# Reordered VectorE and ScalarE work, four banks for the norm's sums, and buffers 128 bytes lower in a two-block model on one core

## The edit

In both layers of the first block: VectorE takes the probabilities, the decayed keys, the states and the normed output ahead of the lower parts of the weights that they stood behind, and the last gated pair ahead of the last lower parts of the attention stage; ScalarE loads its table of logarithms, and makes the last branch's upper parts, ahead of the roundings of a step. The norm's four sums take four banks (6, 7, 4, 5) instead of 6 and 7 in turn. One unused column tile (NLAM) and its instruction go, two small tiles share one allocation, and the start of the buffers behind them moves down by 128 bytes, to the same place modulo 1 KB as the weight slots at the bottom of memory.

```diff
--- before.py
+++ after.py
@@ -334,9 +334,11 @@
 
         V, C = held("V", NVEC), held("C", NCONST)
         MOD, AMOD, GPOST = held("MOD", DEPTH * 3 * KT, 2), held("AMOD", DEPTH * KT, 2), held("GPOST", DEPTH * KT, 2)
-        NLAM, PLAM, LT = held("NLAM", KT), held("PLAM", KT), held("LT", 2, KT)
-        STAT, SELT, R2C = held("STAT", 2, 8), held("SELT", 4), held("R2C", 2)
-        o = at + (LINE - at) % (2 * LINE)
+        PLAM, LT, STAT = held("PLAM", KT), held("LT", 2, KT), held("STAT", 2, 8)
+        small_ = held("SMALL", 8)
+        SELT, R2C = small_[:, 0:4], small_[:, 4:6]
+
+        o = at + (-LINE - at) % KB_
 
         def kb(n):
             return o + n * KB_
@@ -1003,7 +1005,7 @@
 
                 def output_sums():
                     for h in range(GH):
-                        bank = take(6 + h % 2, "N", l, h)
+                        bank = take((6, 7, 4, 5)[h], "N", l, h)
                         pe.wait_ge(og_ready, n.next(og_ready))
                         mm(bank[:, 0:w], ones[:, 0:P], EX[:, 2 * (h % 2) + h // 2, 0:w], start=True, stop=True).then_inc(og_sum, 1)
 
@@ -1470,6 +1472,10 @@
                 for f in range(32):
                     b, i = f // 12, f % 12
                     k = k0 + f
+                    if f == 26:
+                        tables(LN_EXP)
+                    if f == 29:
+                        upper_branch(2)
                     hi_upto(k + lead + more(l, f))
                     if f == 0:
                         upper_branch(0)
@@ -1489,17 +1495,14 @@
                     if f == 13:
                         upper_branch(1)
                     if f == 26:
-                        tables(LN_EXP)
                         for h in range(GH):
                             b_, count = where["N", l, h]
                             act.wait_ge(og_sum, 4 * l + h + 1)
                             A(EX[:, 2 * (h % 2) + h // 2, 0:w], BANK[b_][:, 0:w], ACT.Ln, bias=EPS, scale=1.0 / GDV).then_inc(bank_free[b_], 1)
-                        for h in (2, 3):
+                        for h in range(GH):
                             taken_out("N", l, h)
                         A(EX[:, :, 0:w], EX[:, :, 0:w], ACT.Exp, scale=-0.5).then_inc(og_rstd, 1)
                         tables(EXP_TANH)
-                    if f == 30:
-                        upper_branch(2)
                     if i < 8:
                         act.wait_ge(halves_done, k + 1)
                         if b == 1:
@@ -1934,7 +1937,6 @@
             lam = V[:, VEC["lam"]:VEC["lam"] + KT]
             link(v.tensor_scalar(LT[:, 1, :], lam, -1.0, 0.0, ALU.mult, ALU.max))
             link(v.tensor_tensor(LT[:, 1, :], LT[:, 1, :], LT[:, 0, :], ALU.add))
-            v.tensor_scalar(NLAM[:, :], LT[:, 1, :], -4.0, None, ALU.mult)
             v.tensor_scalar(PLAM[:, :], LT[:, 1, :], 4.0, None, ALU.mult)
             def constants_made():
                 dve.wait_ge(const_in, 16)
@@ -2126,13 +2128,15 @@
                         mod_rows(ROWS_AT[u - 1])
                     if l == 0 and u - 2 in ROWS_AT:
                         mod_columns(ROWS_AT[u - 2])
+                    if u + 2 <= last_u:
+                        normed_probabilities(u + 2)
                     if items:
                         lo_upto(ahead(AT[items[0][0], l, items[0][1]], lead))
-                    if u + 2 <= last_u:
-                        normed_probabilities(u + 2)
                     for kind, j in items:
                         if kind == "g":
                             gate_block(j)
+                    if u == last_u:
+                        gated_pair(3)
                     if items:
                         lo_upto(ahead(AT[items[-1][0], l, items[-1][1]], lead + (items[-1][0] == "gv")))
                     if u in piece_at:
@@ -2147,7 +2151,6 @@
                             wait(lg_mm)
                             v.tensor_scalar(LG[:, i, :], bank_of("lg", l, i)[:, :], vec("gab", 4 * l + i), None,
                                             ALU.add).then_inc(free("lg", l, i), 1)
-                gated_pair(3)
 
                 k0 = AT["merge", l]
                 first = 0 if l == 0 else 2
@@ -2253,23 +2256,22 @@
                     gain_before(1)
                 for f in range(32):
                     b, i = f // 12, f % 12
+                    if f % 6 == 1 and f < 24:
+                        decayed(f // 6)
+                    if f == 27:
+                        normed_output()
+                    if f == 29:
+                        lower_branch(2)
                     lo_upto(k0 + f + lead + more(l, f))
                     if f == 0:
                         lower_branch(0)
                     if f % 6 == 0 and 6 <= f < 24:
                         decays(f // 6)
-                    if f % 6 == 1 and f < 24:
-                        decayed(f // 6)
                     if f % 6 == 4 and f < 24:
                         masked(f // 6)
-                    if f % 6 == 5 and f < 24:
                         states(f // 6)
                     if f == 14:
                         lower_branch(1)
-                    if f == 28:
-                        normed_output()
-                    if f == 31:
-                        lower_branch(2)
                     if i >= 8:
                         branch(b, i - 8)
                 lead += more(l, 32)
```

## The program it belongs to

```python
def trunk_layer(x, xc, ...):
    z = split_columns((rmsnorm(x, pre_g) * (1 + scale) + shift) @ w_in)
    y_mla = ...    # 8 heads of softmax attention over context and sequence, times silu(gate)
    y_pool = ...   # differences of cumulative sums over four windows, times silu(gate)
    y_gla = ...    # gated linear attention: 4 heads, two directions, scanned over chunks of tokens
    merged = g_mla * (y_mla @ w_bm) + g_pool * (y_pool @ w_bp) + g_gla * (y_gla @ w_bg)
    x = x + gate * rmsnorm(merged @ w_out, post_g)

def step(s, inp):                     # of y_gla, for each chunk
    b = jnp.cumsum(aa, axis=2)
    s_new = jnp.exp(b_last) * s + jnp.einsum('bhcd,bhce->bhde', kk * jnp.exp(b_last - b), vv)
    inter = jnp.einsum('bhcd,bhde->bhce', qq * jnp.exp(b), s)
    intra = ...                       # masked products of decayed queries and keys, times vv

def gla_output(o, zz, g):
    o = rmsnorm(o, g)                 # over the 128 values of each head
    return o * jax.nn.silu(zz['gla_gate'])
```

## Where the time went without the edit

| what | value |
|---|---|
| time, median of 3 runs | 1549.53 us (1547.92 to 1549.68) |
| profiled execution: time, span | 1553.25 us, 1551.4 us |
| TensorE matmuls busy | 1450.3 us (93%) |
| VectorE busy | 898.2 us (58%) |
| ScalarE busy | 720.2 us (46%) |
| chain that ended last | TensorE 82%, VectorE 11%, ScalarE 5%, DMA 1% |
| mean granted TensorE clock | 0.974 of full speed |

### One profiled run, no edit

The page is one execution under the profiler, slowest core; times in us unless marked ns, Lnnn a source line. Parts: engine busy times, 40 slices in busy tenths (PEclk is TensorE's granted clock), DMA queues, the critical chain, the costliest instruction groups (busy, mean ns, idle before and its releaser), DMA issues.

```text
span 1551.4 us, 23747 instructions
## 1 busy us (share of the span) xinstructions
PE 1450.3 (93%) x9888; PEld 1250.0 (81%) x9888; DVE 898.2 (58%) x1497; ACT 720.2 (46%) x1152; POOL 90.8 (6%) x125
## 2 busy tenths in 40 slices
PE   4999999899999997999998899988999999899997
PEld 2666667687877784787898798978999989799997
DVE  4454663435453616486376467776666658867652
ACT  4433332532324434544454456565544558654442
POOL 0100000000000020000000001001222000112200
PEclk9999999899999999999999899999999999999999
DMA  8323333122222351332244347433666625456561
GB/s 341 130 109 106 138 123 109 55 73 77 82 82 95 95 213 49 114 104 69 82 153 133 128 133 250 152 94 122 207 198 213 239 82 177 150 169 197 191 190 55
DMA packets 58841, 212.56 MB, mean 137 GB/s; under 512 B 6448, under 2 KB 7728, under 8 KB 58736
## 3 DMA queue, kind: packets, MB, share of 16 engines
q1 hardware_dynamic: 57408, 205.29, 40.3%
q0 software_dynamic: 1328, 5.77, 1.1%
HBM read 209.98 MB, written 1.05 MB: 136 GB/s over the span
## 4 chain that ended last, share of the span: by engine, by line
PE 82%; DVE 11%; ACT 5%; issue 1%; DMA 1%; SPq 0%; ACTq 0%; DVEq 0%
PE B L658 52%; PE B L676 7%; PE B L1090 7%; DVE WL L1884 3%; PE B L802 3%; ACT WH L1287 2%; PE B L1073 1%; PE B L688 1%; PE B L1101 1%; PE B L882 1%; PE B L869 1%; PE B L737 1%; DMA RAW<-wstream 1%; PE B L996 1%; PE B L1063 1%
## 5 line engine op out<-in xcount | busy, mean ns | idle before, releaser
L1884 DVE TENSOR_TENSOR WL<-RAW,WH 128x1024 fp32r<-128x1024 f32 x336 | 411.5, 1232 | 385.2 <-ACT WH L1287 383.7
L658 PE MATMUL B<-XH,WH 128*128 128x256 f32 (+1 forms) x1600 | 509.0, 318 | 4.3 <-DVE ZG L2095 2.7
L658 PE MATMUL B<-XL,WH 128*128 128x256 f32 (+1 forms) x1600 | 493.0, 308 | 0.0
L658 PE MATMUL B<-XH,WL 128*128 128x256 f32 (+1 forms) x1600 | 492.9, 308 | 0.0
L1287 ACT ACTIVATE WH<-RAW 128x1024 fp32r<-128x1024 f32 x336 | 346.9, 1054 | 108.8 <-DMA RAW<-wstream 108.2
L658 PEld LDWEIGHTS B<-XH,WH 128*128 128x128 f32 x1600 | 303.9, 190 | 33.2 <-issue 8.2
L658 PEld LDWEIGHTS B<-XL,WH 128*128 128x128 f32 x1600 | 303.7, 190 | 22.9 <-issue 6.3
L658 PEld LDWEIGHTS B<-XH,WL 128*128 128x128 f32 x1600 | 303.6, 190 | 17.7
L676 PE MATMUL B<-XH,WH 128*128 128x256 f32 (+1 forms) x208 | 72.3, 347 | 25.0 <-DVE XL L2328 13.3
L1090 PE MATMUL B<-HH,WH 128*128 128x256 f32 x304 | 84.3, 277 | 0.0
L1090 PE MATMUL B<-HH,WL 128*128 128x256 f32 x304 | 84.3, 277 | 0.0
(11 more groups left out here) (327 smaller groups left out, 2428.8 us busy)
## 6 DMA issues: line engine op xcount, KB each, us to landing
RAW<-wstream SPq DMA_DIRECT2D x384, 512.0 KB, 4.2
X<-x_t SPq DMA_DIRECT2D x4, 512.0 KB, 7.2
SW<-small POOLq DMA_DIRECT2D x2, 896.0 KB, 7.5
SW<-small POOLq DMA_DIRECT2D x2, 768.0 KB, 6.4
BT<-rel POOLq DMA_DIRECT2D x1, 1024.0 KB, 15.1
X<-consts POOLq DMA_DIRECT2D x1, 768.0 KB, 8.6
out_t<-X SPq DMA_DIRECT2D x3, 256.0 KB, 2.4
BT<-rel POOLq DMA_DIRECT2D x1, 512.0 KB, 10.8
```

The source lines that it names most:

```text
L658: last = mm(out, w, x, start=i == 0, stop=i == len(pairs) - 1)
L1884: v.tensor_tensor(lo_of(h), raw_of(h), hi_of(h).bitcast(f32), ALU.subtract).then_inc(lo_ready, 1)
```

## A guess before measuring

TensorE was taken to bound the kernel where the change acts. Removed waits of 16 us at most, plus 2 us of clock, less 5 us for uncovered waits, gave about 13 us: 1537 us, range 1527 to 1547.

## Measured

Run time went down by 2.2%.

The changed kernel takes 1514.74 us (median of 4 runs, 1513.93 to 1515.34) against 1549.61 us before: 34.9 us less, a ratio of 0.9777 with a 95% interval of 0.976 to 0.9794. The forecast was 1537 us with 1527 as its lower end.

What follows compares the result with a forecast made beforehand.

Steps and rivals of the forecast that it cites:

- TensorE bounds these stages: First block's attention and merge stages: TensorE busy almost throughout, gains only where it stands for VectorE or ScalarE.
- Taking the states ahead: States taken right after the masks: waits for the states' copy, 6.4 and 2.0 us, both go, 8.4 us.
- waits at the norm's sums: Four banks instead of two end the third and fourth sums' wait for ScalarE's logarithms: 4.9 us, counted as 4.
- the waits for the probabilities: TensorE's waits for the probabilities, 2.2 us: about 1 us expected to go.
- the one for the last gated pair: Wait for the last gated pair, behind one weight half: about 1.2 of its 2.7 us expected to go.
- the one for the decayed keys: Wait for the decayed keys: 1.4 us, all expected to be hidden.
- vanished waits uncover the next ones: In these stages weights arrive just in time, so removed waits expose the next: 5 us taken off the gain.
- the matmuls are untouched: First block's attention and merge stages: the change leaves the matmuls themselves as they were; no gain counted there.
- the shift of the buffers: Moving the buffers by 128 bytes: counted as nothing.
- the clock: TensorE ran at half clock after a wait, costing 2.5 us in one stretch; fewer waits may return 2 us.
- The feared way to slower: VectorE stands for ScalarE's exponentials, some 2.5 us in each of eight units, while lower parts queue: twenty us lost, 1556 us.

## Looking back

### Why the time fell by 35 us and not by 13

What the measured outcome is made of, first. With the new order of the jobs alone, at the old buffer places, the kernel took 1523.77 us, 25.8 us less than before; with the buffers moved by 128 bytes alone it took 1542.19 us, 7.4 us less. So the order is the main cause, and by the traces it takes 18.1 us of standing from TensorE (span less busy time, 101.1 to 83.0 us). The other 7.7 us are in part time at half clock, which differs from run to run: by the mean clocks some 4 us between the usual runs (0.977 and 0.979) and 7 us between the two traced ones (0.974 and 0.978), estimates.

- Right: that TensorE bounds these stages and that small VectorE and ScalarE jobs behind weight halves hold it up. Taking the states ahead removes all of the 8.4 us that were counted, and putting them back alone costs 9.5 us. Four banks and the earlier table remove all 4.9 us of waits at the norm's sums, where 4 were counted.
- Of other sizes: the waits for the probabilities shrank by all of their 2.2 us and the one for the last gated pair by 2.2 of 2.7 us, where 1 and 1.2 us were counted; the one for the decayed keys by 0.8 us, where 1.4 were counted. A wait of 1.9 us at the last branch went as well and was not in the sum; with the norm's sums on two banks again and their jobs behind the weights it was there again, with 1.6 us. The waits that the change aimed at shrank by some 20 us, of which a longer wait for the gates took 1.7 us back.
- Wrong: that vanished waits uncover the next ones, for which 5 us were taken off. Of the 5 us the trace shows 1.7: the gates' wait in the second layer's attention stage went from 0.8 to 2.5 us. It did so also with the probabilities put back (2.4 us), so not because the wait ahead of it had gone; in the kernel before, TensorE ran at half clock between the two (0.50 granted from 701.4 to 704.8 us) and so came later. For the rest, the change seems to have covered what it would uncover. With probabilities, keys and gated pair put back together, the waits for the keys are 5.1 us, against 1.4 us before and 0.6 us in the changed kernel, and the kernel takes 11.4 us more. So the keys' move, priced at 1.4 us from the old trace, was worth some 4.5 us, about half of the states' 8.4 us.
- Wrong: that the matmuls are untouched and the shift of the buffers counts as nothing. It is worth 7.4 us alone and 9.0 us when it is taken out of the changed kernel, some of the latter being clock. In the first layer the 512-column products start 232.4 ns after one another where weights and other operand lie 128 bytes apart in their place modulo 1 KB, and 226.7 ns where they lie alike. By the program's list of slots, 58 of the layer's 68 weight halves that enter such products lie in the slots at the bottom of memory, with 24 products each: 1392 x 5.7 ns = 7.9 us, an estimate.
- Too small: the clock, for which 2 us were counted. (1 - mean clock) x span is 40.3 us in the profiled execution before (0.974) and 28.7 us in the one after (0.981), 11.6 us less. But 13 further runs of the kernel before had a median clock of 0.977, and the four of the changed kernel 0.979 to 0.981, which makes the usual gain about 6 us. One profiled run would have overstated it.
- The feared way to slower, VectorE standing for the exponentials while weights queue, hardly came about. In the changed kernel VectorE stands for them 4.1 us in nine waits ahead of the keys and queries, where some 20 were feared, and no wait of TensorE for a weight's lower part is longer than 0.9 us.

In sum: 18.1 us of standing, about 6 us of clock and 7 to 9 us of layout make 31 to 33 of the 34.9 us. The forecast had 16, 2 and nothing for these three, and took 5 us off: the two terms that it had wrong in kind, the 5 us and the nothing, make 12 to 14 of the 22 us that it fell short. The remaining 2 to 4 us of the outcome were not traced to a cause.

### What to carry to other kernels

A list of waits prices each job only in the old schedule. Here the waits for the keys were 1.4 us in the old order and 5.1 us with the states ahead and the keys left behind the weights; so move the whole group, and price it by putting back each part. A change of addresses is a change of its own: read the mean of one matmul in the same stretch before and after, and group it by the slot its weights lie in, before the gain is given to the order.

### What the runs showed of the hardware

A matmul of 512 columns (operands rounded to the matmul's type) took 5 to 6 ns longer (395 against 389 ns, 232.4 against 226.7 ns from start to start) when the place of its weights differed by 128 bytes from that of its other operand, and none longer at a difference of 256 bytes. For the second layer's 256-column products the runs do not tell: their starts had a median distance of 114 ns in all runs, but by the program's addresses their operand lies 64 bytes off the weights' places modulo 128 in every run, so neither 0 nor 128 was tried. The 48 products of 512 columns with which the second layer begins lie 64 bytes off in the same way, and their starts were 232 to 233 ns apart on the mean in all runs, near the dearer value; no run changed that. Why 128 bytes matter the runs do not tell.

After a wait of 2.2 us for the same tile, 0.50 of the clock was granted in one kernel and 1.00 in another, and the runs of one kernel, the changed one with the norm's jobs put back behind the weights, differed in mean clock from 0.973 to 0.981. The Trainium skill, page "TensorE: Matmul & The Clock Gate", section "What's actually happening", says that the window in which the monitor watches TensorE runs freely and does not start anew with the kernel. The traces fit this, in that a wait is followed by a lower clock in some executions and not in others; the window itself they do not show.
